# Weight splits moved between engines, late modulation rows moved behind the branches, and the output projection as plain fp32 products

## The chip, the cores and the metric

The kernel runs on the 8 cores of one Trainium2 chip. Each core computes 128 of the 1024 latent tokens from start to end and exchanges nothing with the others. The metric is the device time in microseconds (us) of the slowest core; it is to be small. A core has TensorE (PE, the matrix engine), VectorE (DVE), ScalarE (ACT), GpSimd (POOL) and SyncE (SP), which here issues the loads of the weights.

## The reference, cut to what matters

One layer of a diffusion backbone: four token mixers side by side (short convolution, neighbourhood attention, Hyena long convolution, Conformer convolution), each with its own output matrix, a gated sum of the four, an output projection `w_o`, and a SwiGLU feed-forward. All data are fp32. D_MODEL is 1024, D_FF 2816.

```python
def mixer(proj, attn, filt, ...):
    y_a = shortconv_branch(...); y_na = attn @ w_na_out
    y_hy = hyena_branch(...);    y_cf = conformer_branch(...)
    g = jax.nn.sigmoid(proj[..., OFF_G:])
    merged = g_0 * y_a + g_1 * y_na + g_2 * y_hy + g_3 * y_cf      # 1024 columns each
    return merged @ w_o

def swiglu(h, w_ffn_in, w_ffn_out):
    a, up = jnp.split(h @ w_ffn_in, 2, axis=-1)
    return (jax.nn.silu(a) * up) @ w_ffn_out

mx = (jax.nn.silu(c) @ w_mod[l] + b_mod[l])[:, None, :]
sh1, sc1, g1, sh2, sc2, g2 = jnp.split(mx, 6, axis=-1)
px = modulate(rmsnorm(x, g_norm1[l]), sh1, sc1) @ w_in[l]
x = x + g1 * run_mixer(px, attn_x, filt)
x = x + g2 * swiglu(modulate(rmsnorm(x, g_norm2[l]), sh2, sc2), w_ffn_in[l], w_ffn_out[l])
```

`g1` and `g2` are the two gates of the residuals; they are rows of 1024 numbers made from `silu(c)` and a part of `w_mod`.

## The kernel before

**Split products.** TensorE multiplies fp32 in two ways here. A plain product (`group`) takes fp32 on both sides. A split product (`group3`, `mm3`) writes each side as a high and a low part in a shorter format and adds three products: high by high, high by low, low by high. The high part of a weight chunk is a copy (`chunk_hi`, ScalarE, into one of `HI_SLOTS` tiles `raw_hi`); the low part is the chunk minus its high part (`raw_lo`, written over the chunk's own place), by VectorE (`chunk_lo`) or GpSimd. `splitter` says which: its two letters are the engines of the high and of the low part (`a`, `d`, `p`). GpSimd works through all chunks of kind `ap` in their order at the end of its program (line 594).

**Loads.** All weights come as chunks of 1 MB, in the order of the list `CHUNKS`. SyncE issues them strictly in this order (`chunk_load`, line 522), each into a slot of a ring that `ring_plan` plans: the slot whose chunk is used first, and SyncE waits until it is used (`freed`). `JOINS` and `LEAVES` add slots to the ring and take them out where other tiles use the memory, with extra waits in `chunk_load`. Chunks used by TensorE count one semaphore, `s_used`, in the order of use; `rank` gives the count to wait for.

**Stages around the change**, all written out by hand for each engine:

1. Head loop (8 heads). TensorE for each head: gate chunk 2h (four plain products of 512 columns), `values(h-1)`, `scores(h)`, gate chunk 2h+1, the turn of the weights, and `gate_strips`: four narrow products (32 columns of the stationary side) that add a chunk `row` to a row of `g1` or `g2`. Two chunks make half a gate. ScalarE copies such a row out (`strips_out`), TensorE sums it over partitions (`gate_row_sum`), and VectorE adds it to `modr` (`gate_row`). The strips lie in heads 1 to 7, the row sums in heads 2, 4 and 6 and behind the loop. GpSimd splits branch chunks 0 to 3.
2. Branch stage. `branch` is called for Z_A, Z_CF, Z_HY, Z_NA, two halves of 512 columns each (n = 0 to 7): twelve products of a split group into bank n mod 4. VectorE multiplies each half by its gate (`ytmp`) and adds it to `mrg` (lines 1701, 1702); `s_yev` counts the halves. Between them stand low parts of later chunks.
3. Output projection. `mrg` is turned (`s_mtr`), split into `mT_hi` and `mT_lo`, and multiplied by the four `wo` chunks in split groups, one 512-column half after the other. VectorE makes `x1` (residual) in two halves (lines 1727, 1728), ScalarE and VectorE its norm, VectorE `x1n` (line 1741); TensorE turns it, ScalarE applies scale and shift (`h2T`), VectorE splits it.
4. Feed-forward, 11 rounds of 256 hidden columns. TensorE for round i: `hidden(i, 0)` (12 products), `hidden_turn(i-1)`, `hidden(i, 1)`, `ffn_out(i-1)` (12 products). ScalarE: high part of `fi` 2i+2, `gT_hi` of i-1, high part of `fi` 2i+3, `sg` (the SiLU, which waits for `hidden(i, 1)`), high part of `fo` i. VectorE: low part of `fi` 2i+2, `gT_lo` of i-1, low part of `fi` 2i+3, `gh`. GpSimd: low part of `fo` i.

## Time and profile before

| | |
|---|---|
| Median of 3 runs | 619.39 us (619.36 to 622.83) |
| Profiled execution | 618.49 us; span of the slowest core (7) 616.7 us |
| Spans of the eight cores | 604.9 to 616.7 us |
| Busy share of the span | PE 89%, DVE 69%, ACT 35%, POOL 30% |
| Chain that ended last, by engine | PE 60%, DVE 21%, DMA 8%, issue 5%, ACT 4% |
| Read from HBM | 123.80 MB, 202 GB/s over the span |

The profile is one execution. The chain that ended last is followed back from the last instruction, at each step to what released it or to the instruction before it on its engine. "Granted clock" is TensorE's clock as a share of full speed: 1.00 is 2.4 GHz, 0.50 is 1.2 GHz. A busy TensorE is not TensorE at its peak, since its products are pipelined and their ends are modelled: two products that follow each other without a gap overlap in the rows. Spans of GpSimd are rough. The timelines give start and duration in us; a releaser in brackets is inferred from semaphores.

### The profile page before, as it was taken

The page shows a single profiled execution, that of the slowest core. Times are in us where ns is not written, and L with a number is a line of the kernel's source. Part 1 is how long each engine was busy: PE and PEld are TensorE (multiplying, and loading weights), DVE is VectorE, ACT ScalarE, POOL GpSimd, SP SyncE. Part 2 cuts the span into 40 slices and gives each one's busy share as a digit, 9 for nine tenths or more (in the row PEclk, how much of TensorE's full clock was granted, in tenths as well). Part 3 has the DMA queues.
Part 4 walks back from the last instruction along what each step waited for, and adds up shares of the span by engine and source line. Part 5 has one row for each costly group of instructions (what it writes and reads, how often), then busy time and mean ns, then how long its engine had stood idle before and what let it go on. Part 6 is the DMA issues. An engine that isn't in the chain of part 4 may idle for free.

```text
span 616.7 us, 6419 instructions; the slowest of 8 cores (604.9 to 616.7 us)
## 1 busy us (share of the span) xinstructions
PE 546.8 (89%) x2456; PEld 391.0 (63%) x2456; DVE 423.3 (69%) x612; ACT 217.5 (35%) x243; POOL 182.4 (30%) x88
## 2 busy tenths in 40 slices
PE   1467999998999999989997889999997759999996
PEld 0125778765768888758886455455475647777775
DVE  4788995897549989222799478832249785677674
ACT  2534520122120030222110134434374476667661
POOL 0000325212223533000445200081259212644641
PEclk9976999998999999989999989999999888999999
DMA  8994710033020320469851699988779696999800
GB/s 231 342 339 144 244 68 1 0 136 138 0 98 39 138 68 24 181 234 326 287 185 33 203 313 345 339 317 285 255 230 346 228 359 250 317 339 341 335 0 34
DMA packets 21120, 124.74 MB, mean 202 GB/s; under 512 B 2145, under 2 KB 4321, under 8 KB 7266
## 3 DMA queue, kind: packets, MB, share of 16 engines
q1 hardware_dynamic: 19072, 119.05, 55.7%
q10 hardware_dynamic: 2018, 5.29, 3.0%
q8 instruction: 19, 0.31, 0.2%
q14 instruction: 11, 0.09, 0.0%
HBM read 123.80 MB, written 0.52 MB: 202 GB/s over the span
## 4 chain that ended last, share of the span: by engine, by line
PE 60%; DVE 21%; DMA 8%; issue 5%; ACT 4%; SPq 1%; DVEq 0%; ACTq 0%
PE ps L704 11%; PE ps L706 10%; PE ps L705 10%; PE ps L775 9%; DMA mod_w<-in_w 4%; PE ps L822 4%; ACT raw_hi L1046 3%; DVE raw_lo L1683 3%; DVE mrg L1702 2%; PE ps L624 2%; PE ps L602 2%; DMA raw<-in_w 2%; PE ps L890 2%; PE ps L864 2%; DMA a_b<-in_bias 1%
## 5 line engine op out<-in xcount | busy, mean ns | idle before, releaser
L1683 DVE TENSOR_TENSOR raw_lo<-raw,raw_hi 128x2048 fp32r<-128x2048 f32 x27 | 76.1, 2817 | 26.4 <-ACT raw_hi L1046 26.3
L594 POOL TENSOR_TENSOR raw_lo<-raw,raw_hi 128x2048 fp32r<-128x2048 f32 x14 | 69.1, 4935 | 78.8 <-ACT raw_hi L1046 78.8
L1046 ACT ACTIVATE raw_hi<-raw 128x2048 fp32r<-128x2048 f32 x41 | 78.4, 1913 | 30.0 <-PE ps L706 30.0
L775 PE MATMUL ps<-raw,ho 128*128 128x512 f32 x144 | 67.6, 613 | 2.3 <-DMA raw<-in_w 2.3
L704 PE MATMUL ps<-h_hi,whi 128*128 128x512 f32 x128 | 55.0, 430 | 4.6 <-DVE h_lo L1375 4.6
L548 POOL TENSOR_TENSOR zero<-zero 128x1 f32<-128x1 f32 x14 | 4.6, 330 | 172.9 <-PE ps L706 172.9
L822 PEld LDWEIGHTS ps<-ho,raw 128*128 128x128 f32 x384 | 47.2, 190 | 10.0 <-issue 10.0
L822 PE MATMUL ps<-ho,raw 128*128 128x130 f32 (+1 forms) x384 | 48.0, 283 | 5.9 <-DVE x L1573 3.3
L775 PEld LDWEIGHTS ps<-raw,ho 128*128 128x128 f32 x144 | 26.8, 194 | 39.1 <-issue 34.3
L706 PE MATMUL ps<-h_hi,wlo 128*128 128x512 f32 x128 | 50.4, 394 | 0.0
L705 PE MATMUL ps<-h_lo,whi 128*128 128x512 f32 x128 | 50.4, 394 | 0.0
L704 PE MATMUL ps<-whi,h_hi 128*128 128x512 f32 x112 | 44.2, 395 | 0.4 <-DVE o L1462 0.4
L567 POOL TENSOR_TENSOR accb<-accb,pb 128x1024 f32<-128x1024 f32 x7 | 22.4, 3205 | 74.2 <-DVE pb L1585 74.2
L706 PE MATMUL ps<-whi,h_lo 128*128 128x512 f32 x112 | 43.6, 389 | 0.0
L705 PE MATMUL ps<-wlo,h_hi 128*128 128x512 f32 x112 | 43.6, 389 | 0.0
L704 PE MATMUL ps<-raw_hi,h_hi 128*128 128x512 f32 x88 | 36.2, 412 | 1.9 <-DVE h_lo L1747 1.9
L1046 ACT ACT_TABLE_LOAD x28 | 35.9, 1283 | 3.0 <-PEq L1941 1.7
L551 POOL TENSOR_TENSOR wlo<-raw,whi 128x1024 fp32r<-128x1024 f32 x14 | 36.3, 2591 | 1.2
L706 PE MATMUL ps<-raw_hi,h_lo 128*128 128x512 f32 x88 | 35.1, 399 | 0.0
L705 PE MATMUL ps<-raw_lo,h_hi 128*128 128x512 f32 x88 | 35.0, 398 | 0.0
L704 PEld LDWEIGHTS ps<-h_hi,whi 128*128 128x128 f32 x128 | 24.5, 192 | 14.3 <-issue 7.8
L1601 DVE SCALAR_TENSOR_TENSOR cfo<-cfm,v_sb,cfo 128x128 f32<-128x128 f32 x120 | 32.2, 345 | 0.1
(255 smaller groups left out, 1052.1 us busy)
## 6 DMA issues: line engine op xcount, KB each, us to landing
raw<-in_w SPq DMA_DIRECT2D x99, 1024.0 KB, 8.0
mod_w<-in_w SPq DMA_DIRECT2D x8, 1024.0 KB, 28.9
xr<-in_xc SPq DMA_DIRECT2D x8, 512.0 KB, 13.9
a_b<-in_bias ACTq DMA_DIRECT2D x8, 320.0 KB, 9.8
xr<-in_xc SPq DMA_DIRECT2D x1, 1024.0 KB, 11.4
modr<-in_gbias ACTq DMA_DIRECT2D x1, 1024.0 KB, 15.0
ho<-in_xc SPq DMA_DIRECT2D x1, 632.0 KB, 14.1
xo_t<-in_xown ACTq DMA_DIRECT2D x1, 512.0 KB, 10.5
```

The lines of the kernel that those rows point to most:

```text
L551: nc.gpsimd.tensor_tensor(wlo[:, s % 2, :], part, whi[:, s % 2, :].bitcast(F32), ALU.subtract).then_inc(s_split, 1)
L567: nc.gpsimd.tensor_tensor(accb[:, :, :], accb[:, :, :], pb[:, j % 2, :, :], ALU.add).then_inc(s_pim, 1)
L594: nc.gpsimd.tensor_tensor(raw_lo[SLOT[WHERE[kind, i]]][:, :], place[:, :], hi_place(kind, i)[:, :].bitcast(F32), ALU.subtract).then_inc(s_ ...
L602: return nc.tensor.transpose(o, x, ident)
L704: mmul(o, a_hi, b_hi, start=start, stop=False)
L705: mmul(o, a_hi, b_lo, start=False, stop=False)
L706: return mmul(o, a_lo, b_hi, start=False, stop=stop)
L775: mm = mmul(o, x[:, k0 + k, :], place[:, k * width:(k + 1) * width], start=start and k == 0, stop=stop and k == n - 1)
L822: mm = mmul(o, place[:, (KT * j + k) * P:(KT * j + k + 1) * P], ho[:, k, t0:t0 + width], start=k == 0, stop=k == KT - 1)
L1046: return nc.scalar.activation(o, i, f, **kw)
L1601: own.mark(stt(out=o, in0=x, scalar=wj, in1=o, op0=ALU.mult, op1=ALU.add))
L1683: tt(raw_lo[SLOT[WHERE[kind, i]]][:, :], place[:, :], hi_place(kind, i)[:, :].bitcast(F32), ALU.subtract).then_inc(s_lod, 1)
```

## The change

1. Order of the loads: the chunks `row` 4 to 7 leave the head loop's part of `CHUNKS`. `row` 4 is loaded behind branch 7, `row` 5 to 7 behind `wo` 3 and ahead of `fi` 0. The ring changes with it: slot 5 moves from 68 KB to 160 KB and joins at `wo` 0, slot 13 joins at `own` 4 and leaves at gate 10. In the new plan `row` 5, 6, 7 and `fi` 0 take the slots of branch 4, 5, 6 and 7, `fi` 1 that of `row` 4, `fi` 2 that of `wo` 0.
2. Strips 4 to 7 and row sums 2 and 3 go from the head loop to the output projection and the feed-forward, with their evictions and sums into `modr`.
3. Splits: the odd branch chunks get their low part from VectorE instead of GpSimd; GpSimd keeps the `fo` chunks. A fifth tile `raw_hi` is added. Branch 4's parts are made ahead of the branch loop, branch 5's at n = 0, 6's at n = 2, 7's at n = 3, `fi` 0's at n = 4, `fi` 1's and 2's ahead of `x1`.
4. Output projection: no splits. `mrg`'s halves are turned and copied (`mT`), and four groups of four plain products follow, ordered so that the first two need only the first half of `mT`; the `wo` chunks are laid out for it.
5. `x1n` is made in two halves, each with its own wait.

```diff
@@ -62,11 +62,12 @@
...
         CHUNKS += [("row", 0), ("row", 1)]
-    if _h >= 2:
+    if _h in (2, 3):
         CHUNKS += [("row", _h)]
...
         CHUNKS += [("branch", 0), ("branch", 1)]
-CHUNKS += [("branch", j) for j in range(2, 8)] + [("wo", j) for j in range(4)] + [("fi", 0), ("fi", 1)]
+CHUNKS += [("branch", j) for j in range(2, 8)] + [("row", 4)] + [("wo", j) for j in range(4)]
+CHUNKS += [("row", j) for j in range(5, 8)] + [("fi", 0), ("fi", 1)]
 for _i in range(1, FG):
@@ -75,18 +76,18 @@
...
 SPLIT_KINDS = ("u", "kv")
-OWN_SPLIT = [c for c in CHUNKS if c[0] in ("branch", "wo", "fi", "fo")]
-HI_SLOTS = 4
+OWN_SPLIT = [c for c in CHUNKS if c[0] in ("branch", "fi", "fo")]
+HI_SLOTS = 5
 MOD_KB = (116, 124, 80, 88, 96, 104, 140, 148)
 MOD_COLS = (D, D + HALF, 0, HALF)
-RAW_KB = (132, 140, 148, 80, 88, 68, 116, 124, 185, 20, 28, 177, 40, 48)
+RAW_KB = (132, 140, 148, 80, 88, 160, 116, 124, 185, 20, 28, 177, 40, 48)
 SLOTS = 3
 JOINS = {("own", 2): 10, ("own", 3): 8, ("own", 8): 9, ("row", 0): 3, ("row", 1): 4, ("gate", 4): 12,
-         ("gate", 5): 13, ("gate", 10): 5, ("branch", 0): 11,
-         ("branch", 6): 6, ("branch", 7): 7, ("wo", 0): 8, ("fi", 3): 9, ("fo", 0): 10}
-LEAVES = {("gate", 1): 8, ("gate", 2): 9, ("gate", 6): 10, ("gate", 8): 12, ("row", 4): 13, ("branch", 1): 11}
+         ("own", 4): 13, ("branch", 0): 11,
+         ("branch", 6): 6, ("branch", 7): 7, ("row", 4): 8, ("wo", 0): 5, ("fi", 3): 9, ("fo", 0): 10}
+LEAVES = {("gate", 1): 8, ("gate", 2): 9, ("gate", 6): 10, ("gate", 8): 12, ("gate", 10): 13, ("branch", 1): 11}
 Z_A, Z_CF, Z_NA, Z_HY = range(4)
@@ -154,7 +155,7 @@
...
         return "pp"
-    return "ap" if kind == "fo" and i < FG - 1 or kind in ("branch", "wo") and i % 2 else "ad"
+    return "ap" if kind == "fo" and i < FG - 1 else "ad"
 def split_rank(kind, i, part):
@@ -227,7 +228,7 @@
...
         raw_lo = [at(f"raw_lo{i}", kb, [P, CH], F32R) for i, kb in enumerate(RAW_KB)]
-        raw_hi = [at(f"raw_hi{i}", kb, [P, CH], F32R) for i, kb in enumerate((96, 104, 40, 48))]
+        raw_hi = [at(f"raw_hi{i}", kb, [P, CH], F32R) for i, kb in enumerate((96, 104, 40, 48, 68))]
         f_h = at("f_h", 156, [P, NLAG])
@@ -279,8 +280,7 @@
...
         xo_t = at("xo_t", 193, [P, D])
-        mT_hi = at("mT_hi", 56, [P, KT, P], F32R)
-        mT_lo = at("mT_lo", 60, [P, KT, P], F32R)
+        mT = at("mT", 56, [P, KT, P])
         h2T = at("h2T", 0, [P, KT, P])
@@ -509,9 +508,10 @@
...
                     sp.wait_ge(s_pim, NBLK - 1)
-                elif CHUNKS[n] == ("gate", 10):
-                    sp.wait_ge(s_inv, 1)
+                elif CHUNKS[n] == ("wo", 0):
+                    sp.wait_ge(s_aot, 1)
+                    sp.wait_ge(s_zcf, NB)
                 elif CHUNKS[n] == ("branch", 6):
@@ -898,13 +898,15 @@
...
                     pe.wait_ge(s_csl, 1)
-                if kh == 0 and g:
+                if kh == 0 and 0 < g < 3:
                     pe.wait_ge(s_rtaken, g)
-                strips(bank(7), place, kh).then_inc(s_used, 1)
+                strips(bank(7 if g < 3 else 2), place, kh).then_inc(s_used, 1)
             def gate_row_sum(g):
                 pe.wait_ge(s_rcp, g + 1)
+                if g == 3:
+                    pe.wait_ge(s_rtaken, 3)
                 mmul(bank(7), ones, lrow2[g % 2][:, :], start=True, stop=True).then_inc(s_rsum, 1)
@@ -936,7 +938,7 @@
...
                 scores(h)
-                if h in (2, 4, 6):
+                if h in (2, 4):
                     gate_row_sum(h // 2 - 1)
@@ -945,7 +947,7 @@
...
                     gate_strips(0)
-                if h:
+                if 0 < h < 4:
                     gate_strips(h)
@@ -964,7 +966,6 @@
...
             pe.wait_ge(s_zlop, 1)
-            gate_row_sum(3)
             branch(Z_A)
@@ -980,26 +981,36 @@
             branch(Z_NA)
-            for half in range(2):
+            def merged_turn(half):
...
                     c = 4 * half + k
-                    mm = turn(bank(6 + half)[:, k * P:(k + 1) * P], mrg[:, c * P:(c + 1) * P])
+                    mm = turn(bank(MERGE_BANK[half])[:, k * P:(k + 1) * P], mrg[:, c * P:(c + 1) * P])
                 mm.then_inc(s_mtr, 1)
+            def merged_out(i):
+                kh, half = divmod(i, 2)
+                pe.wait_ge(s_mT, kh + 1)
+                group(bank(4 + half), mT, "wo", i, 4, start=kh == 0, stop=kh == 1, k0=4 * kh).then_inc(s_used, 1)
+            merged_turn(0)
+            gate_strips(4)
+            merged_out(0)
+            merged_turn(1)
+            for i in range(1, 4):
+                merged_out(i)
+            for m in range(5, 8):
+                gate_strips(m)
             for half in range(2):
-                for kh in range(2):
-                    pe.wait_ge(s_mTlo, kh + 1)
-                    mm = group3(bank(4 + half), mT_hi, mT_lo, "wo", 2 * half + kh, 4, start=kh == 0, stop=kh == 1,
-                                k0=4 * kh)
-                    mm.then_inc(s_used, 1)
-            pe.wait_ge(s_x1n, 1)
-            for half in range(2):
+                pe.wait_ge(s_x1n, half + 1)
                 for k in range(4):
...
                 mm.then_inc(s_h2tr, 1)
+            gate_row_sum(2)
             def hidden(i, kh):
@@ -1011,6 +1022,8 @@
...
                 pe.wait_ge(s_gh, i + 1)
+                if i == 0:
+                    pe.wait_ge(s_rcp, 4)
                 if i >= 2:
@@ -1037,6 +1050,8 @@
...
                     ffn_out(i - 1)
+                if i == 1:
+                    gate_row_sum(3)
             hidden_turn(FG - 1)
@@ -1066,7 +1081,7 @@
...
                     act.wait_ge(s_rsum, g - 1)
-                copy(lrow2[g % 2][:, :], bank(7)).then_inc(s_rcp, 1)
+                copy(lrow2[g % 2][:, :], bank(7 if g < 3 else 2)).then_inc(s_rcp, 1)
             def row_out(g):
@@ -1190,7 +1205,7 @@
...
                     act.dma_start(modr[:, :, :], gbias).then_inc(s_gb, 16)
-                if h % 2:
+                if h in (1, 3):
                     strips_out(h // 2)
@@ -1204,26 +1219,25 @@
...
                 copy(hi_place(kind, i)[:, :], place[:, :]).then_inc(s_hia, 1)
+            act.wait_ge(s_inv, 1)
+            chunk_hi("branch", 4)
             act.wait_ge(s_ln, 1)
...
             copy(z_hi[Z_CF][:, :, :], z[Z_CF][:, :, :]).then_inc(s_zcfhi, 1)
-            chunk_hi("branch", 4)
+            chunk_hi("branch", 5)
             act.wait_ge(s_aot, 1)
             copy(z_hi[Z_NA][:, :, :], bank(4)).then_inc(s_zna, 1)
-            for i in range(5, 8):
+            for i in range(6, 8):
                 chunk_hi("branch", i)
-            for i in range(3):
-                chunk_hi("wo", i)
+            chunk_hi("fi", 0)
             for half in range(2):
                 act.wait_ge(s_mtr, half + 1)
-                copy(mT_hi[:, 4 * half:4 * half + 4, :], bank(6 + half)).then_inc(s_mT, 1)
-            chunk_hi("wo", 3)
-            chunk_hi("fi", 0)
-            chunk_hi("fi", 1)
-            chunk_hi("fi", 2)
+                copy(mT[:, 4 * half:4 * half + 4, :], bank(MERGE_BANK[half])).then_inc(s_mT, 1)
+            for i in range(1, 4):
+                chunk_hi("fi", i)
             rsqrt(rs[:, 2:3], vcol("eps"), 1)
@@ -1232,11 +1246,13 @@
...
             func(rs[:, 2:3], rs[:, 1:2], ACT.Abs_reciprocal_sqrt).then_inc(s_r2, 1)
-            chunk_hi("fi", 3)
+            strips_out(2)
             for k in range(KT):
...
+            strips_out(3)
             def hidden_turned(i):
@@ -1648,7 +1664,7 @@
...
                        ALU.mult).then_inc(s_zhy, 1)
-                if h in (2, 4, 6):
+                if h in (2, 4):
                     gate_row(h // 2 - 1)
@@ -1683,6 +1699,7 @@
...
                    ALU.subtract).then_inc(s_lod, 1)
+            chunk_lo("branch", 4)
             dve.wait_ge(s_zcfhi, 1)
@@ -1702,32 +1719,25 @@
...
                 if n == 0:
-                    gate_row(3)
-                    chunk_lo("branch", 4)
+                    chunk_lo("branch", 5)
                 if n == 1:
...
                        ALU.subtract).then_inc(s_znalo, 1)
-                if n == 3:
-                    chunk_lo("branch", 6)
-                if n == 5:
-                    chunk_lo("wo", 0)
-            for half in range(2):
-                dve.wait_ge(s_mT, half + 1)
-                tt(mT_lo[:, 4 * half:4 * half + 4, :], bank(6 + half).rearrange("p (c t) -> p c t", c=4),
-                   mT_hi[:, 4 * half:4 * half + 4, :].bitcast(F32), ALU.subtract).then_inc(s_mTlo, 1)
-            chunk_lo("wo", 2)
-            chunk_lo("fi", 0)
+                if n in (2, 3):
+                    chunk_lo("branch", 4 + n)
+                if n == 4:
+                    chunk_lo("fi", 0)
+            chunk_lo("fi", 1)
+            chunk_lo("fi", 2)
             dve.wait_ge(s_xown, 16)
...
                 t = slice(half * HALF, (half + 1) * HALF)
-                dve.wait_ge(s_used, rank(WHERE["wo", 2 * half + 1], read_by_pe))
+                dve.wait_ge(s_used, rank(WHERE["wo", 2 + half], read_by_pe))
                 own.done(tt(ytmp[:, t], bank(4 + half), modr[:, half, :], ALU.mult))
                 tt(x1[:, t], ytmp[:, t], xo_t[:, t], ALU.add).then_inc(s_x1, 1)
-                if half == 0:
-                    chunk_lo("fi", 1)
             dve.wait_ge(s_ss2, 1)
@@ -1738,8 +1748,9 @@
...
             dve.wait_ge(s_x1, 2)
-            ts(x1n[:, :], x1[:, :], rs[:, 2:3], None, ALU.mult).then_inc(s_x1n, 1)
-            chunk_lo("fi", 2)
+            for half in range(2):
+                t = slice(half * HALF, (half + 1) * HALF)
+                ts(x1n[:, t], x1[:, t], rs[:, 2:3], None, ALU.mult).then_inc(s_x1n, 1)
             for half in range(2):
@@ -1758,6 +1769,8 @@
...
                 chunk_lo(*(("fi", 2 * i + 3) if i + 1 < FG else ("fo", i)))
+                if i in (0, 2):
+                    gate_row(2 + i // 2)
                 dve.wait_ge(s_sil, i + 1)
@@ -1775,6 +1788,7 @@
 COL_BANK = (7, 7, 2, 3)
+MERGE_BANK = (6, 2)
 FILTER_BANK = (4, 0, 4, 0)
@@ -1829,7 +1843,7 @@
...
         elif kind == "wo":
-            c = _rows(w_o[:, i // 2 * HALF:(i // 2 + 1) * HALF], 4 * h, 4)
+            c = _rows(w_o[:, h * HALF:(h + 1) * HALF], 4 * (i // 2), 4)
         elif kind == "fi":
```

## Rows read from the trace of the kernel before

**Rows 1.** busy time by stretch: PE, PEld, DVE, ACT, POOL, TensorE clock, DMA share, GB/s
```profile
460.00:470.00 10.00, 10.00 (x46) 8.24 (x46) 9.56 (x7) 7.83 (x5) 6.96 (x2) 1.00 0.98 310
470.00:480.00 10.00, 5.73 (x19) 4.25 (x18) 9.93 (x4) 2.26 (x3) 8.74 (x2) 0.83 1.01 386
560.00:580.00 20.00, 18.68 (x81) 14.75 (x82) 14.81 (x11) 14.27 (x12) 9.55 (x2) 1.00 0.99 352
```
**Rows 2.** chain of waits, end of the head loop: start us, us, engine, tile, line
```profile
446.17 3.63 PE ps L775 x8
450.56 1.00 PE ps L624 x8
451.56 1.71 PE ps L890 x14
453.26 0.91 PE ps L908 x2
```
**Rows 3.** timeline of ScalarE, last head: start us, us, operation, tiles, shapes
```profile
450.66 0.59 ACT L1046 ACTIVATE a_pt<-ps 128x512 f32<-128x512 f32 x1
```
**Rows 4.** timeline of VectorE, branch stage
```profile
463.63 4.18 DVE L1702 TENSOR_TENSOR mrg<-mrg,ytmp 128x512 f32<-128x512 f32 x1
481.61 2.29 DVE L1683 TENSOR_TENSOR raw_lo<-raw,raw_hi 128x2048 fp32r<-128x2048 f32 x1
485.99 0.69 DVE L1702 TENSOR_TENSOR mrg<-mrg,ytmp 128x512 f32<-128x512 f32 x1
```
**Rows 5.** timeline of GpSimd, branch stage
```profile
462.62 4.64 POOL L594 TENSOR_TENSOR raw_lo<-raw,raw_hi 128x2048 fp32r<-128x2048 f32 x1 [6.85 <-ACT raw_hi L1046]
```
**Rows 6.** timeline of TensorE, branch stage: two products twelve apart
```profile
465.43 0.39 PE L704 MATMUL ps<-raw_hi,z_hi 128*128 128x512 f32 x1
468.15 0.39 PE L704 MATMUL ps<-raw_hi,z_hi 128*128 128x512 f32 x1
```
**Rows 7.** SyncE weight loads issued from 453 to 454 us (branch 6, 7)
```profile
L522 SPq DMA_DIRECT2D raw<-in_w x2: 327/380/432, 453.3 to 453.7; - x2
DMA to landing us min/median/max: 6.7/8.1/9.6
```
**Rows 8.** weight load issued at 471.1 us (fi 2)
```profile
L522 SPq DMA_DIRECT2D raw<-in_w x1: 328/328/328, 471.1 to 471.1; - x1
DMA to landing us min/median/max: 13.1/13.1/13.1
```
**Rows 9.** weight load issued at 486.7 us (fi 3)
```profile
DMA to landing us min/median/max: 6.0/6.0/6.0
```
**Rows 10.** busy time in two single microseconds (columns of Rows 1)
```profile
487.00:488.00 1.00, 1.00 (x5) 0.98 (x5) 0.41 (x1) 0.11 (x1) 0.00 (x0) 0.50 0.00 0
490.00:491.00 1.00, 1.00 (x5) 0.81 (x5) 1.00 (x1) 0.29 (x1) 0.63 (x1) 1.00 1.10 434
```
**Rows 11.** timeline of VectorE, second half of x1
```profile
502.21 0.69 DVE L1728 TENSOR_TENSOR x<-ytmp,xo_t 128x512 f32<-128x512 f32 x1
```
**Rows 12.** timeline of TensorE, turns of x1n and first feed-forward product
```profile
505.58 1.97 PE L602 MATMUL ps<-m_sb,x1n 128*128 128x128 f32 x8 [5.78 <-DVE x1n L1741]
509.48 0.80 PE L704 MATMUL ps<-raw_hi,h_hi 128*128 128x512 f32 x1 [1.93 <-DVE h_lo L1747]
```
**Rows 13.** timeline of TensorE, first products of two neighbouring ffn_out
```profile
532.94 0.50 PE L704 MATMUL ps<-raw_hi,gT_hi 128*128 128x512 f32 x1 [0.41 <-DVE gT_lo L1752]
542.10 0.50 PE L704 MATMUL ps<-raw_hi,gT_hi 128*128 128x512 f32 x1 [0.45 <-DVE gT_lo L1752]
```
**Rows 14.** timeline of ScalarE in a feed-forward round
```profile
532.56 0.38 ACT L1046 ACTIVATE sg<-ps 128x256 f32<-128x256 f32 x1 [0.56 <-PE ps L706]
532.84 1.91 ACT L1046 ACTIVATE raw_hi<-raw 128x2048 fp32r<-128x2048 f32 x1
```
**Rows 15.** timeline of GpSimd and of VectorE in the same round
```profile
534.83 4.73 POOL L594 TENSOR_TENSOR raw_lo<-raw,raw_hi 128x2048 fp32r<-128x2048 f32 x1 [4.43 <-ACT raw_hi L1046]
...
538.00 3.71 DVE L1683 TENSOR_TENSOR raw_lo<-raw,raw_hi 128x2048 fp32r<-128x2048 f32 x1 [2.58 <-ACT raw_hi L1046]
```

More of the change, by code:

```diff
@@ L323, in layer_program @@
         s_znalo = sem("s_znalo")
-        s_mTlo = sem("s_mTlo")
         s_h2lo = sem("s_h2lo")
```

## Prediction

> **What bounds the kernel now.** I read, in this order, the cores' spans, the busy time by stretch, the chain of waits from the attention heads to the end, and the engines' timelines around it. All times are core 7's, the slowest. In the head loop TensorE never stops: the chain is its fp32 gate products, score products, strips (four 32-column products that make a late modulation row) and row sums [rows 2]. In the branch stage the chain goes to VectorE. The add `mrg`, 0.69 us when alone, took 4.18 us; GpSimd's `raw_lo` began at 462.62, took 4.64, and the add ended 0.55 us behind it [rows 4, 5]. So a VectorE operation that reads two SBUF tensors stands still until a running GpSimd one is over. This happens three times, TensorE falls to 5.73 us busy in ten [rows 1], and `mrg` is whole only at 486.68 [rows 4]. Loads fill the DMA engines from 453 us on [rows 1]. In the feed-forward a round is 9.16 us, start to start of `ffn_out` [rows 13], and the same lock is in it: VectorE's `raw_lo` started at 538.00, took 3.71 instead of 2.29, and ended 2.2 us after GpSimd's (534.83 plus 4.73) [rows 4, 15].
>
> **The change, step by step.** Sums are against the profiled execution (span 616.7, time 618.49 us); the median of the runs shown is 619.39, 0.90 higher.
>
> Head loop. Strips 4 to 6 and row sum 2 leave it: 3 x 1.00 + 0.91 = 3.9 us [rows 2]. Strips 7 stood between the last weight turn (ended 450.56) and `values(7)`, which needs ScalarE's copy `a_pt`, ready at 451.25 [rows 3]: of its 1.00 only 0.3 is won. `values(7)` ends 4.2 us earlier, at 449.1, and row sum 3 no longer stands behind it, so branch A starts 5.1 us earlier. Slots for the gate loads are as far ahead as before; nothing waits for them.
>
> Branch stage. The odd weight splits go from GpSimd to VectorE: 2.29 us each [rows 4], no lock left, and branch 4 is split ahead of the loop. TensorE's eight groups cost 2.72 each [rows 6] and end at about 471.5 instead of 482.5. Had VectorE only this to do, `mrg` would be whole at 473.7: 13 us won.
>
> It has more. After the fifth half of `mrg` (n = 4, done at 467.5) VectorE now runs `chunk_lo("fi", 0)`, which needs ScalarE's high part, which needs the load of `fi` 0. That load is now the eleventh behind the wait for `values(7)`: branch 6 and 7, row 4, four `wo`, rows 5 to 7, `fi` 0; its slot is branch 7's. Before, the same queue's first landed at 453.3 + 6.7 = 460.0 [rows 7], its ninth at 471.1 + 13.1 = 484.2 [rows 8]: 3.03 us apiece, the DMA engines full. The new first lands 4.3 earlier, at 455.7, the eleventh ten intervals later: 486.0. No slot holds this queue up (branch 7 is used at 471.5, more than a landing ahead). The bounds are the rates of the two stretches: 310 GB/s is 3.38 us for a load (489.5), 386 GB/s is 2.72 (482.9) [rows 1]; I take the mean that the queue itself showed. The Trainium skill (DMA: Bandwidth & Descriptors, Measured) gives a core about 358 GB/s when both cores of a memory pair stream; by that a load is 2.93 us and `fi` 0 lands at 485.0, 1.0 us off the sum.
>
> Then high part 1.91 [rows 14] to 488.0, low part 2.29 to 490.3, and the three halves of `mrg` left, each twice 0.69 and gaps, 1.45: 491.8, 493.2, 494.7. The last half is 8.0 us later than before (486.68), with TensorE idle from 471.5 to 493.2.
>
> Output projection. Sixteen fp32 products replace 48: a group of four is 3.63 us, as for a gate chunk [rows 2], against 2.72. The clock fell to half in each gap of 4 us and came back after about 3 to 4 us of work (0.50 at 487, 1.00 at 490) [rows 10]; I charge that to the first work: turns 1.1, strips 4 at 1.9, `wo` 0 at 4.3, to 500.6. Second turns 0.4, three groups 10.9: 512.0. Strips 5 to 7 follow beside VectorE's work, hidden. `x1`: the load of `fi` 2 waits until `wo` 0 is used, lands 6.0 later [rows 9], its two parts end at 510.8, and VectorE then makes both halves of `x1` by 513.8, against 502.21 + 0.69 = 502.90 [rows 11]: 10.9 us later. Here the late row loads do not cost; the place of the low part ahead of `x1` costs 0.3.
>
> To the first feed-forward product: 6.58 us before (509.48) [rows 12], now 5.5: the half `x1n` gives 0.35, and its turns, 1.97 for eight at the half clock [rows 12], give 0.7. Row sum 2 fills an idle wait. Start: 519.3. No gap of 4 us precedes it, so the half clock of before goes too (about ten products, 2 us). Four groups of 2.72 and a turn end at 530.3; `ffn_out(0)`, row sum 3 (0.95), two groups and a turn at 539.6.
>
> Feed-forward rounds. The fifth `hi` slot lets ScalarE make the high part of the next round's chunk without waiting for `fo`. But it does so behind that of `fo`, and GpSimd's low part of `fo` starts first. The path is: last hidden product used, `sg`, high part of `fo` (532.84, 1.91), GpSimd 534.83 to 539.56, VectorE 2.27, `gT_lo`, `ffn_out` at 542.10 [rows 13 to 15]: 9.73 us from that product, every piece of it kept. So a round stays 9.16, and the fifth slot is worth nothing; if the lock were not what ends it, up to the 0.6 us by which 9.16 exceeds three groups, a turn and the restart would come back in each of nine rounds, 5 us. The Trainium skill (SBUF, SBUF: two separate sides) says of this pair of engines that whichever starts first has the port for its whole instruction; by that rule the later one cannot gain from being ready sooner, and 3.71 against 2.29 agrees. `ffn_out(2)` starts at 539.6 + 9.7 = 549.3 against 542.10: 7.2 later, kept to the end. The row evictions (0.6 ScalarE) and sums into `modr` (0.69 VectorE) lie in idle time of these engines; if their cover goes, 2.6 us in all. The loads run at 3 us (352 GB/s) [rows 1], three to a round; `fi` 6, needed near 533, lands near 525.
>
> Sum: 618.49 + 7.2 = 625.7 for such an execution; against the median, 619.39 + 7.2 = 626.6. I forecast 626.5, its own range 623 to 631 (the load's bounds -3.1 and +3.5, the clock 1 either way).
>
> **Rivals.** (a) The fifth slot does shorten the rounds: -5, net +2, 621.5. For it: VectorE's wait is shown as one for `raw_hi`. Against: both `raw_lo` ends match GpSimd's end. Chance 0.13. (b) Faster: `fi` 0 does not hold VectorE, because the loads go far quicker or the low part is not on `mrg`'s path. Then `mrg` is whole at 473.7, `wo` ends at 488.5, the feed-forward starts near 497 and the end is 12 us earlier: 607.5. It decides if `fi` 0's high part is there by 467.5, so the load by 465.6, 1.0 us a load. Against: no row is below 2.7. Chance 0.07. (c) The queue is slower still: with all cores loading eleven in a row instead of nine, 3.6 us a load puts `fi` 0 at 491.7 and the late `fi` 1 to 3 push `x1` by another 2: 634. For it: 310 GB/s while others load too. Chance 0.08. The forecast has 0.72.
>
> **Numbers.** A measurement tells about 1% (6.2 us, so 625.6) from no change. The forecast's range straddles it: 0.52 of its 0.72 slower, 0.20 within. With (c): slower 0.60; with (a): within 0.33; (b) faster 0.07. Range 620.5 to 632: it takes in (a), leaves out (b) and half of (c).
>
> **What would show it.** VectorE idle some 20 us behind the fifth `mrg`, released by ScalarE's `raw_hi` and that by a load; TensorE idle 471 to 493; `mrg`'s adds all 0.69; the first `ffn_out` intervals 9 to 10 us, then 9.16. An idle of VectorE under 12 us there, or rounds of 8.6, would prove me wrong.

## Result: 1.5% slower, by the load that the forecast named

The changed kernel took 628.09 us (median of 4 runs, 626.88 to 630.07) beside 619.76 us for the kernel before in the same session (619.36 to 622.83, 4 runs): ratio 1.0151, 95% interval [1.0110, 1.0192]. The forecast was 626.5 us, range 620.5 to 632. The profiled execution took 629.03 us, its slowest core (6) 627.2. Some executions, of whatever kernel, have a lower granted clock on the cores of one die and are longer (one of e5's four below took 691.33 us, one of e11's 652.09): ratios with an interval leave them out, while e1 to e4, which have no other executions, and e11, which has two, are compared by medians alone.

Cores' spans and mean granted clock, after:

```profile
core 0: 612.5 us, clock 0.969
core 1: 620.5 us, clock 0.964
core 2: 624.8 us, clock 0.957
core 3: 615.1 us, clock 0.964
core 4: 615.2 us, clock 0.967
core 5: 622.8 us, clock 0.961
core 6: 627.2 us, clock 0.933
core 7: 622.2 us, clock 0.936
```

Two things lie in these lines. Every core is later, so the cost is in the program. And cores 6 and 7 had a lower clock than the others, of which more below; which core comes last, and by how much, changes from one execution to the next. For this reason I compare means over the eight cores from here on.

Timeline of VectorE, core 6, branch stage and projection (start us, us, engine, line, operation, shapes; in brackets the idle time ahead and who ended it):

```profile
460.36 0.69 DVE L1719 TENSOR_TENSOR mrg<-mrg,ytmp 128x512 f32<-128x512 f32 x1
482.75 2.29 DVE L1699 TENSOR_TENSOR raw_lo<-raw,raw_hi 128x2048 fp32r<-128x2048 f32 x1 [21.69 <-ACT raw_hi L1061]
485.68 0.69 DVE L1719 TENSOR_TENSOR mrg<-mrg,ytmp 128x512 f32<-128x512 f32 x1
...
488.58 0.69 DVE L1719 TENSOR_TENSOR mrg<-mrg,ytmp 128x512 f32<-128x512 f32 x1
498.69 2.29 DVE L1699 TENSOR_TENSOR raw_lo<-raw,raw_hi 128x2048 fp32r<-128x2048 f32 x1 [9.42 <-ACT raw_hi L1061]
503.40 2.29 DVE L1699 TENSOR_TENSOR raw_lo<-raw,raw_hi 128x2048 fp32r<-128x2048 f32 x1 [2.42 <-ACT raw_hi L1061]
...
507.65 0.69 DVE L1740 TENSOR_TENSOR x<-ytmp,xo_t 128x512 f32<-128x512 f32 x1
```

The adds that took 4.18 us [rows 4] take 0.69, so the wait for GpSimd is gone. In its place VectorE stands still for 21.69 us between the fifth half of `mrg` (the first add shown) and the three that are left. The chain of waits of the same core says what it stands for:

```profile
465.50 15.23 DMA raw<-in_w
480.73 0.02 issue
480.75 1.92 ACT raw_hi L1061
...
482.75 2.29 DVE raw_lo L1699
...
488.99 1.87 PE ps L624 x8
490.86 3.91 PE ps L775 x8
494.77 0.02 issue
494.79 0.33 SPq L522
495.11 0.04 issue
495.16 9.65 DMA raw<-in_w
504.81 0.02 issue
504.83 1.92 ACT raw_hi L1061
```

A load, ScalarE's high part of `fi` 0, VectorE's low part, and only then the adds. Then the same pattern twice more. The slot of `wo` 0 comes free at 494.79; the load of `fi` 2, issued into it at once, lands at 501.44, 6.65 us later, and its two parts hold `x1`: the low part is the one at 503.40 above, with 2.42 us of idle time ahead of it. The load of the chain, issued 0.37 us behind it and 9.65 us on its way, is that of `fi` 3; its high part holds ScalarE ahead of the norm of `x1`. ScalarE on the same core, the high parts of `fi` 2 and `fi` 3:

```profile
501.46 1.91 ACT L1061 ACTIVATE raw_hi<-raw 128x2048 fp32r<-128x2048 f32 x1 [2.86 <-DMA raw<-in_w]
504.83 1.92 ACT L1061 ACTIVATE raw_hi<-raw 128x2048 fp32r<-128x2048 f32 x1 [1.46 <-DMA raw<-in_w]
```

The busy time by stretch shows TensorE's side (columns as in [rows 1]; core 6):

```profile
470.00:480.00 10.00, 0.00 (x0) 0.00 (x0) 0.00 (x0) 0.00 (x0) 0.00 (x0) 0.50 0.97 374
480.00:490.00 10.00, 2.13 (x12) 0.92 (x12) 6.35 (x7) 2.51 (x2) 0.00 (x0) 0.50 0.00 1
```

From 470 to 480 no engine computes while the DMA engines are 0.97 busy at 374 GB/s. Before, the same ten microseconds had VectorE at 9.93 [rows 1].

Means over the eight cores of the two profiled executions, in us from the span's start:

| | before | after | difference |
|---|---|---|---|
| first gated product (`mrg` from the bank) | 450.7 | 446.5 | -4.2 |
| last add of `mrg` ends | 480.2 | 487.9 | +7.7 |
| first product of the feed-forward | 502.8 | 513.4 | +10.6 |
| first `ffn_out` | 517.15 | 524.88 | +7.7 |
| nine rounds from there | 81.85 | 83.94 | +2.1 |

On cores 0 to 5 the nine rounds took 82.4, 0.6 more than before; the rest of the 2.1 comes from cores 6 and 7. Where a core stands in its span differs between two executions (the first row is -13.3 on core 7 and -0.6 on core 6), so distances within a span say more than these differences.

### The profile page after: what moved, and what is told of

Same layout as the page of the kernel before. It is cut to its first block, busy times and chain, and to the rows that moved or that the text cites. A ratio compares the mean times of both kernels' runs of the same rounds, so it can differ in the third digit from the quotient of the medians.

```text
span 627.2 us, 6368 instructions; the slowest of 8 cores (612.5 to 627.2 us)
## 1 busy us (share of the span) xinstructions
PE 552.5 (88%) x2440; PEld 394.8 (63%) x2440; DVE 417.0 (66%) x611; ACT 208.2 (33%) x239; POOL 159.9 (25%) x84
## 4 chain that ended last, share of the span: by engine, by line
PE 68%; DVE 13%; DMA 12%; ACT 2%; issue 2%; SPq 2%; DVEq 0%; ACTq 0%
PE ps L704 14%; PE ps L706 14%; PE ps L705 14%; PE ps L775 8%; DMA raw<-in_w 6%; DMA mod_w<-in_w 5%; PE ps L822 4%; PE ps L602 2%; PE ps L890 2%; PE ps L864 2%; PE ps L624 2%; DMA a_b<-in_bias 1%; DVE macc L1449 1%; DVE z L1585 1%; PE ps L679 1%
## 5 line engine op out<-in xcount | busy, mean ns | idle before, releaser
L1699 DVE TENSOR_TENSOR raw_lo<-raw,raw_hi 128x2048 fp32r<-128x2048 f32 x27 | 83.2, 3083 | 53.5 <-ACT raw_hi L1061 52.7
L1061 ACT ACTIVATE raw_hi<-raw 128x2048 fp32r<-128x2048 f32 x37 | 69.8, 1910 | 32.4 <-DMA raw<-in_w 32.4
L594 POOL TENSOR_TENSOR raw_lo<-raw,raw_hi 128x2048 fp32r<-128x2048 f32 x10 | 46.7, 4672 | 125.6 <-ACT raw_hi L1061 125.6
L775 PE MATMUL ps<-raw,ho 128*128 128x512 f32 x144 | 65.8, 600 | 1.6 <-DMA raw<-in_w 1.6
L822 PEld LDWEIGHTS ps<-ho,raw 128*128 128x128 f32 x384 | 48.9, 196 | 10.0 <-issue 10.0
L822 PE MATMUL ps<-ho,raw 128*128 128x130 f32 (+1 forms) x384 | 49.7, 289 | 5.9 <-DVE x L1589 3.3
L704 PE MATMUL ps<-whi,h_hi 128*128 128x512 f32 x112 | 44.2, 395 | 0.4 <-DVE o L1478 0.4
L567 POOL TENSOR_TENSOR accb<-accb,pb 128x1024 f32<-128x1024 f32 x7 | 22.4, 3204 | 72.0 <-DVE pb L1601 72.0
L704 PE MATMUL ps<-raw_hi,h_hi 128*128 128x512 f32 x88 | 39.5, 449 | 0.3 <-DVE h_lo L1758 0.3
L706 PE MATMUL ps<-raw_hi,h_lo 128*128 128x512 f32 x88 | 37.7, 428 | 0.0
L705 PE MATMUL ps<-raw_lo,h_hi 128*128 128x512 f32 x88 | 37.7, 428 | 0.0
L704 PEld LDWEIGHTS ps<-h_hi,whi 128*128 128x128 f32 x128 | 24.3, 190 | 13.3 <-issue 5.6
## 6 DMA issues: line engine op xcount, KB each, us to landing
xo_t<-in_xown ACTq DMA_DIRECT2D x1, 512.0 KB, 11.1
```

What stands on the lines that cost most here:

```text
L567: nc.gpsimd.tensor_tensor(accb[:, :, :], accb[:, :, :], pb[:, j % 2, :, :], ALU.add).then_inc(s_pim, 1)
L594: nc.gpsimd.tensor_tensor(raw_lo[SLOT[WHERE[kind, i]]][:, :], place[:, :], hi_place(kind, i)[:, :].bitcast(F32), ALU.subtract).then_inc(s_ ...
L704: mmul(o, a_hi, b_hi, start=start, stop=False)
L705: mmul(o, a_hi, b_lo, start=False, stop=False)
L706: return mmul(o, a_lo, b_hi, start=False, stop=stop)
L775: mm = mmul(o, x[:, k0 + k, :], place[:, k * width:(k + 1) * width], start=start and k == 0, stop=stop and k == n - 1)
```

## Experiments

There were three sessions: runs e1 to e4 on one chip (kernel before: 629.18 us), e5 to e8 and e9 to e12 on another (626.57 and 625.40 us). On both chips the granted clock in the feed-forward was mostly 0.81, so their times are not those of the first pair: ratios go to the kernel before of the same session, stages are read as distances in a trace. In e1 to e4, as in the kernel before beside them, cores 4 to 7 had a mean clock of 0.90 to 0.92 and cores 0 to 3 one of 0.92 to 0.96. In the table, "add" and "product" are the means over eight cores of the time from the first gated product to the end of the last add, and to the first product of the feed-forward; "rounds" is the mean sum of the nine intervals behind the first `ffn_out`.

| kernel | time us | ratio | add | product | rounds |
|---|---|---|---|---|---|
| before (e6) | 626.57 | 1 | 29.8 | 52.3 | 85.8 |
| change (e5) | 637.63 | 1.017 | 42.0 | 67.5 | 86.6 |
| e1, parts of `fi` 0 behind the loop | 627.73 | 0.998 | 21.2 | 53.4 | 86.1 |
| e2, and the other `fi` parts late | 623.30 | 0.991 | 21.3 | 47.2 | 86.6 |
| e3, `fi` 0 loaded ahead of rows 5 to 7 | 633.61 | 1.007 | 32.9 | 58.4 | 86.4 |
| e4, one load more | 644.11 | 1.024 | 44.7 | 70.5 | 86.9 |
| e7, before with odd low parts on VectorE | 617.57 | 0.985 | 23.0 | 45.4 | 86.2 |
| e8, before with unsplit projection | 624.60 | 0.998 | 27.5 | 50.4 | 85.5 |
| e9, change with four slots | 636.85 | 1.016 | 37.2 | 62.7 | 86.1 |
| e10, e7 and e8 together | 620.61 | 0.991 | 22.4 | 46.0 | 86.0 |
| e11, rows 4 to 7 late in the rounds | 619.01 | 0.990 | 21.2 | 43.7 | 90.4 |
| e12, e11 with `fo` low parts on VectorE | 617.58 | 0.987 | 21.3 | 44.2 | 88.6 |

The theory (A) is the forecast's: VectorE waits in the branch stage's adds for `fi` 0's load, whose time is set by its place in the queue. Its rivals: the unsplit projection is what costs; or the adds are held by something else.

**The dose of loads (e1, e3, e4).** e1 takes the wait out of the adds, e3 shortens it, e4 makes it longer.

```
e1:  -            chunk_hi("fi", 0)        (ScalarE, ahead of the mT copies; now behind them)
     -                if n == 4:
     -                    chunk_lo("fi", 0)
     +            chunk_lo("fi", 0)         (VectorE, behind the loop)
e3:  -CHUNKS += [("row", j) for j in range(5, 8)] + [("fi", 0), ("fi", 1)]
     +CHUNKS += [("fi", 0)] + [("row", j) for j in range(5, 8)] + [("fi", 1)]
     +READ_AT[WHERE["fi", 0]] = WHERE["row", 7] + 0.5     (for the plan of the ring)
e4:  +                if CHUNKS[n] == ("row", 5):
     +                    sp.dma_start(spare[:, :], w[n]).then_inc(s_spare, 16)
     +            act.wait_ge(s_spare, 16)                (ScalarE, behind the norm)
```

> The changed kernel with one edit: both parts of fi 0 (ScalarE's high part, VectorE's low part) are made behind the branch stage, the high part behind the two copies mT. Theory A (the wait for fi 0's load inside the mrg loop is what costs): VectorE's idle of about 21 us behind the fifth half of mrg goes, mrg is whole some 20 us earlier; but the low parts of fi 0, 1 and 2 still stand ahead of x1, so x1 waits for fi 2's load, and the end is 11 to 15 us earlier than the changed kernel's 628.1: 613 to 617, ratio to the kernel before 0.990 to 0.996. Theory B (the loss is the plain fp32 products of the output projection and the half clock behind the stage): the wait only moves to another place, within 3 us of 628.

> The changed kernel with fi 0 loaded ahead of rows 5 to 7 instead of behind them; the program order of all engines is that of the changed kernel. Theory A with the queue as its size: fi 0 lands three loads of 3.03 us earlier, VectorE's idle falls from 21.7 to about 12.5 us, the end is 8 to 10 us earlier, 618 to 620, ratio 0.998 to 1.002. Rival: it is branch 7's use that releases fi 0's load and not the queue ahead of it, or the wait is hidden: under 3 us.

> The changed kernel with one load of 1 MB more, into memory that nothing reads, issued ahead of row 5 and so ahead of fi 0. Theory A: fi 0 lands 3.0 us later, VectorE's idle is about 24.7 us, the end 2.5 to 3.5 us later: 630.6 to 631.6. Rival (the queue has room, the use of branch 7 decides): no change of the idle, end within 1 us.

VectorE's low part of `fi` 0 on core 0, timelines of e3, e4, the change again (e5), and e1:

```profile
480.77 2.29 DVE L1700 TENSOR_TENSOR raw_lo<-raw,raw_hi 128x2048 fp32r<-128x2048 f32 x1 [13.52 <-ACT raw_hi L1062]
```

```profile
483.98 2.29 DVE L1704 TENSOR_TENSOR raw_lo<-raw,raw_hi 128x2048 fp32r<-128x2048 f32 x1 [24.30 <-ACT raw_hi L1065]
```

```profile
486.79 2.29 DVE L1699 TENSOR_TENSOR raw_lo<-raw,raw_hi 128x2048 fp32r<-128x2048 f32 x1 [21.66 <-ACT raw_hi L1061]
```

```profile
481.55 2.29 DVE L1698 TENSOR_TENSOR raw_lo<-raw,raw_hi 128x2048 fp32r<-128x2048 f32 x1 [15.46 <-ACT raw_hi L1061]
```

On this core three loads fewer ahead of `fi` 0 take 8.1 us from the idle time, one more adds 2.6: 2.7 us a load. The means over eight cores are 12.9, 24.6 and 21.9 us (e3, e4, e5): 11.7 us between e3 and e4, which lie four loads apart on one chip, 2.9 us a load. The run differs by 10.5 us, the mean span of cores 0 to 3, which kept the higher clock, by 11.8: nearly all of it reaches the end. That is (A) in numbers, and neither rival of the two expectations gives this slope: the one had under 3 us, the other none. The distances from the change were forecast less well. e3 has a ratio of 1.007, outside its 0.998 to 1.002, and is 0.010 below the change (6.5 us) where 8 to 10 us were expected; e4 is 0.006 above it (4 us) where 2.5 to 3.5 were. Both comparisons go from one chip to another; the one from e3 to e4 does not.

In e1 the adds are over 20.8 us sooner than in the change, but the wait is not gone: it now stands ahead of `x1`, 15.46 us of it, and the product of the feed-forward comes 14.1 us sooner, 1.1 later than before. The ratio 0.998 lies 1 to 5 us above what I had written down. Theory B's "within 3 us of 628" fits the time alone, and by chance: it was meant against the change, whose ratio of 1.017 would be 640 us on this chip, 12 us more than e1. Taking the wait out of the adds alone brings the change back to the kernel before, not below it.

**The whole queue of parts late (e2).** The low part of `fi` 0 between the halves of `x1`, those of `fi` 1 and 2 behind `x1n` and `h2`, the high parts of `fi` 2 and 3 behind `h2T`.

```
            (VectorE)                                  (ScalarE)
     if half == 0:                                     for i in range(2):   # was 4
+        chunk_lo("fi", 0)                                 chunk_hi("fi", i)
 ...                                                   ... h2T ...
+    chunk_lo("fi", 1)   # behind x1n                 +for i in range(2, 4):
+    chunk_lo("fi", 2)   # behind h2                  +    chunk_hi("fi", i)
```

> As the run before, and besides fi 0's low part stands between the two halves of x1, fi 1's behind x1n, fi 2's behind h2, and ScalarE makes the high parts of fi 2 and 3 behind h2T, so that no load but fi 0's can hold x1. Theory A: x1 is done about 12 us earlier than in the kernel before, rounds stay 9.16 us: 606 to 610, ratio 0.979 to 0.985. Theory B: no faster than the kernel before, 619 or more. If the loads bind (three rows and the wo chunks ahead of fi 0): 612 to 616, with TensorE idle ahead of the first feed-forward products.

Faster than before by 5.9 us, less than the 9 to 13 of theory A. The ratio 0.991 is that of the third outcome of the expectation, in which the loads bind. VectorE on core 0:

```profile
483.52 0.69 DVE L1736 TENSOR_TENSOR ytmp<-ps,modr 128x512 f32<-128x512 f32 x1 [11.32 <-PE ps L775]
487.38 2.29 DVE L1700 TENSOR_TENSOR raw_lo<-raw,raw_hi 128x2048 fp32r<-128x2048 f32 x1 [2.44 <-ACT raw_hi L1061]
```

The first half of `x1` now waits for TensorE; the second, at 489.59, for the parts of `fi` 0. Behind it the norm waits for another load, that of `fi` 1, whose high part stands ahead of it on ScalarE. The chain of waits on the same core (1.28 us is ScalarE's next instruction, a table load ahead of the norm), and TensorE's late strips and the turns of `x1n`:

```profile
472.16 16.79 DMA raw<-in_w
488.98 1.91 ACT raw_hi L1061
490.91 1.28 ACT L1061
```

```profile
487.32 2.78 PE L624 MATMUL ps<-raw,csp 128*32 128x512 f32 x24
495.38 1.97 PE L602 MATMUL ps<-m_sb,x1n 128*128 128x128 f32 x8 [5.27 <-DVE x1n L1752]
```

From the last add to the feed-forward's product are 26.0 us, against 22.5 before (e6), although `x1` no longer stands behind three loads. The late strips 5 to 7 are not what costs: behind them TensorE is idle on every core, for 1.9 to 6.4 us. On every core the table load starts as soon as the high part of `fi` 1 is made. So two loads of the same queue still hold `x1` and its norm. How the 3.5 us divide between them, strips 4 and the longer unsplit products (0.4 to 1.2 us: e8 against before 22.9 to 22.5, e10 against e7 23.6 to 22.4) was not measured.

**The parts of the change, put on the kernel before (e5 to e8, e10).** e7 moves the odd low parts to VectorE, nothing else; e8 makes the projection unsplit, nothing else; e10 does both.

```
e7:  -    return "ap" if kind == "fo" and i < FG - 1 or kind in ("branch", "wo") and i % 2 else "ad"
     +    return "ap" if kind == "fo" and i < FG - 1 else "ad"
     +    chunk_lo("branch", 5)  # n == 1     chunk_lo("branch", 7)  # n == 4
     +    chunk_lo("wo", 1), chunk_lo("wo", 3)  # beside chunk_lo("wo", 2)
e8:  -    mm = group3(bank(4 + half), mT_hi, mT_lo, "wo", ...)
     +    mm = group(bank(4 + half), mT, "wo", ...)
```

> The change itself, timed beside the kernel before on this chip, so that the other runs have both ends. Every theory: 1.010 to 1.020 of the kernel before; VectorE idle for about 21.5 us behind the fifth add of the head loop, first product of the feed-forward some 10 us later than before on the same core, intervals of the output products 9.1 to 9.2 us where the granted clock is 0.97 to 1.00 and about 9.7 us where it is 0.81.

> The kernel before, for its trace on this chip: intervals of its output products. If the 9.16 us rounds belong to the work of the other engines, they stay 9.16 us at a clock of 0.97 to 1.00 and grow to about 9.7 us on cores at 0.81; if the change brought the 0.81 with it, no core of this run shows it.

> The kernel before, with nothing changed but the engine of the odd low parts of branch and output-projection weights: VectorE in place of GpSimd, so that nothing of GpSimd's runs beside the adds of the head loop. Theory A (the long adds of 4.2 us are VectorE waiting for GpSimd's subtraction of SBUF tiles): all sixteen adds take 0.69 us, the last is done 5 to 6 us earlier, and the whole is faster by 5 to 6 us, ratio about 0.990 to 0.992. Rival (the long adds come from something else in the head loop, or the four extra subtractions of 2.3 us on VectorE eat the gain): the last add within 1 us of before, ratio 0.998 to 1.003.

> The kernel before, with only its output projection changed, to unsplit products (no parts of these weights and of the merged rows are made); splits, slots and load order stay. Theory A (the projection's splits cost VectorE and GpSimd some 2.6 us ahead of the last add, the unsplit products cost TensorE 0.9 us more for each group, of which about 1.6 us lie on the path): within 1 us of before to 2.5 us faster, ratio 0.996 to 1.002. Rival (the unsplit products are what made the changed kernel slower): ratio 1.008 or more.

> The kernel before with both edits of the two last runs of their kind: odd low parts of the branch weights on VectorE and the output projection as unsplit products, so the half of the change that needs no new load order. Theory A (both edits take from the same seconds, GpSimd's subtractions of the projection's parts beside the adds): the sum is less than the two gains of 9.0 and 2.0 us, 8 to 11 us faster than before, ratio 0.982 to 0.987. Rival 1 (they add, or more, since VectorE has two subtractions fewer behind the adds): 0.980 or less. Rival 2 (the longer unsplit products give part back once the adds are early): 0.988 to 0.992.

e5: ratio 1.0173 [1.0146, 1.0201], as expected; its first product of the feed-forward is 12.7 us later than in e6, a little more than the 10 expected. e7: 0.9850 [0.9822, 0.9878]. e8: 0.9979 [0.9959, 0.9999]. e10: 0.9906 [0.9871, 0.9941]. VectorE on core 0 in the kernel before (e6), and then in e7:

```profile
464.18 3.76 DVE L1702 TENSOR_TENSOR mrg<-mrg,ytmp 128x512 f32<-128x512 f32 x1
...
468.70 5.09 DVE L1702 TENSOR_TENSOR mrg<-mrg,ytmp 128x512 f32<-128x512 f32 x1
...
476.75 4.32 DVE L1702 TENSOR_TENSOR mrg<-mrg,ytmp 128x512 f32<-128x512 f32 x1
```

```profile
460.03 0.69 DVE L1702 TENSOR_TENSOR mrg<-mrg,ytmp 128x512 f32<-128x512 f32 x1
...
461.48 0.69 DVE L1702 TENSOR_TENSOR mrg<-mrg,ytmp 128x512 f32<-128x512 f32 x1
...
465.13 0.69 DVE L1702 TENSOR_TENSOR mrg<-mrg,ytmp 128x512 f32<-128x512 f32 x1
```

Three adds of 3.76, 5.09 and 4.32 us become 0.69 when GpSimd has nothing to do beside them: 11.1 us less. VectorE pays 2.29 back for each of the four parts it has taken over, two of them ahead of the last add: 11.1 - 4.6 = 6.5. Measured, that add is 6.9 us sooner, the feed-forward's first product 7.0, and the whole 9.0. I had expected 5 to 6 and a ratio of 0.990 to 0.992, so the gain came out larger than forecast; the two microseconds that the end has over the product are not explained by the rounds (86.2 against 85.8), and since one profiled execution stands for each, I leave them open. The long adds are the wait for GpSimd: shown. The unsplit projection alone costs nothing (-2.0 us; its low parts are gone from GpSimd and VectorE, and the last add is 2.3 us sooner), so the rival that it makes the change slow has fallen. On top of e7 it costs: 3.5 us between the two ratios, with intervals that just overlap (0.9878 and 0.9871), and 0.6 us at the first product. So e10 came out as the second rival of its expectation, not as the theory: with GpSimd out of the way, the projection's parts delayed no add by much (the last is 0.6 us sooner without them), and the longer products were left, 1.2 us from the last add to the feed-forward. The rest of the 3.5 us is open.

**The fifth slot (e9).**

```
-HI_SLOTS = 5
+HI_SLOTS = 4
```

> The changed kernel with four slots for high parts in place of five (the high part of fi 0 goes back behind the last copies of the merged rows), nothing else moved out of its round. Theory A (the feed-forward's rounds are set by other work, not by the number of slots): output products 9.1 to 9.2 us apart at a granted clock of 0.97 to 1.00, 9.6 to 9.8 us at 0.81, as in the change. Ahead of them the low part of fi 0 has its high part later but its wait for the load is gone from the head loop, so the last add comes early and x1 is held instead: whole kernel 0.999 to 1.008 of the kernel before, that is up to 8 us below the change. Rival (the fifth slot is what the rounds gain by): rounds 0.3 us or more longer than in the change, and the whole slower than the change.

This is the whole of the edit: `fi` 0's parts stayed where the change has them, so the sentences of the expectation on a wait gone from the loop, and its 0.999 to 1.008, describe an edit that was not in the kernel. What it tells is the part on slots. Ratio 1.0164 [1.0117, 1.0212] beside 1.0173: no difference; the rounds 86.1 beside 86.6 us, no longer for having four slots. The clock was mostly 0.81 in both, where TensorE's own work fills the round, so for a clock of 1.00 this run says nothing; there it is the first pair that tells, 9.16 us with four slots (before) and with five (the change). TensorE on core 0 in the branch stage:

```profile
457.28 0.50 PE L704 MATMUL ps<-raw_hi,z_hi 128*128 128x512 f32 x1 [3.29 <-DVE z_lo L1704]
```

In the change no such gap is there. With one slot fewer the second branch starts later, the first gated product is 4.9 us later behind `values(7)`, VectorE's idle time in the adds on core 0 is 16.66 instead of 21.66, and the last add ends at 492.8 instead of 492.6 us of the span (means over eight cores). Five microseconds lost ahead of a wait for a load cost nothing: the wait shortens by as much. The same reading holds the other way for what the change won from GpSimd: its shorter adds only made this wait longer. It does not hold for the 4 us of the head loop, since the queue itself begins there: on core 6 of the changed kernel `values(7)` ends at 443.14 us, and the first of the eleven loads is issued at 443.17.

**The late rows in the rounds (e11, e12).** On e1: the loads, strips and sums of gate rows 4 to 7 go into rounds 7 and 9 of the feed-forward, so that `fi` 0 comes seventh and not eleventh. e12 also takes the low parts of `fo` from GpSimd.

```
e11: -CHUNKS += [("branch", j) for j in range(2, 8)] + [("row", 4)] + [("wo", j) for j in range(4)]
     -CHUNKS += [("row", j) for j in range(5, 8)] + [("fi", 0), ("fi", 1)]
     +CHUNKS += [("branch", j) for j in range(2, 8)] + [("wo", j) for j in range(4)] + [("fi", 0), ("fi", 1)]
     +    if _i in (7, 9):
     +        CHUNKS += [("row", _i - 3), ("row", _i - 2)]
e12: -    return "ap" if kind == "fo" and i < FG - 1 else "ad"
     +    return "ad"
     +                if i + 1 < FG:
     +                    chunk_lo("fo", i)
```

> The changed kernel with the parts of fi 0 made behind the head loop, and all four gate rows 4 to 7 loaded and used late in the feed-forward (rounds 7 and 9), so that fi 0's load is seventh after the branch weights' in the queue and not eleventh. Theory A (what the change lost it lost to fi 0's load, 3 us for each 1 MB load ahead of it, and the feed-forward's rounds have room for 4 MB more late in it): the first product of the feed-forward 10 us earlier than before, ratio 0.980 to 0.988. Rival (the late rows cost in their rounds what they save ahead of them: four turns of TensorE of 1.0 us each and four loads): ratio 0.990 to 0.998, with rounds 7 to 10 visibly longer than the ones ahead.

> The run above with the low parts of the fo weights on VectorE in place of GpSimd, so that no instruction of GpSimd's stands beside VectorE's in the feed-forward. If the lock between the two engines sets the rounds: output products 8.5 to 8.6 us apart where the granted clock is 0.97 to 1.00, 3 to 6 us off the whole against the run above. If TensorE's own work sets them where its clock is 0.81: 9.6 to 9.8 us there as before, and nothing gained. If the loads set them: 9.1 to 9.2 us at either, and nothing gained.

The first product is 8.6 us (e11) and 8.1 us (e12) nearer to the first gated product than before, 9.9 and 10.2 us sooner in the span. The end is 6.4 and 7.8 us sooner (e12: 0.9867 [0.9822, 0.9911]; for e11 there is no interval). e12 is 1.4 us faster than e11, less than the 3 to 6 expected. Nearly half of e11's gain is given back in the rounds: intervals seven and nine are 11.5 and 10.7 us where those of before are 9.6 and 8.6, 4.6 us over nine rounds. The first product came as the theory had it, and the rival was right about the rounds. Busy time by stretch, core 0 of e11 and then of e12, a round each at the same granted clock:

```profile
523.50:533.10 9.60, 9.24 (x39) 7.28 (x38) 7.74 (x5) 6.50 (x7) 4.59 (x1) 0.90 1.01 351
```

```profile
526.10:535.20 9.10, 9.10 (x39) 7.52 (x38) 7.38 (x6) 6.18 (x5) 0.00 (x0) 0.90 0.99 339
```

With GpSimd at work TensorE misses 0.36 us in such a round; without it TensorE is busy throughout, and the round is 9.10 us for 9.60. At 0.81 the rounds are 9.72 us in both where TensorE is busy throughout; on cores 0 to 3 of e11, where it is not, they go to and fro between 9.6 and 9.8. So the wait for GpSimd is part of a round when the clock is up, TensorE's own work sets it when the clock is down, and the loads do not set it down to 9.1 us. No run shows a round of e12 at a steady clock of 1.00, so the 8.5 us expected there stay open.

The fastest version is e7, the kernel before with one line and four calls changed: 617.57 us beside 626.57, and 20 us faster than the change on the same chip. e12 is level with it (0.9867 and 0.9850, intervals overlap).

## Why the prediction was right, and where it was off

**Head loop.** Forecast: `values(7)` ends 4.2 us sooner and branch A starts 5.1 sooner. Means over eight cores: 4.6 and 5.1; over cores 0 to 5, 3.7 and 4.2. Right within what two single executions can tell, and shown in the trace alone.

**GpSimd's wait gone.** Forecast: all adds 0.69; measured so. In the change the gain was unseen, as the forecast said; e7 shows it by itself, 6.9 us at the last add.

**`fi` 0's load.** Forecast: VectorE idle some 20 us, released by ScalarE and that by a load; measured 21.69. Forecast of the last add: +8.0 us; measured +7.7. A load was priced at 3.03 us in the sum and was cheaper: on core 6 the first of the eleven was issued at 443.2 and landed 7.9 us later, the eleventh at 480.73, 2.96 us apiece; and 2.9 at its user between e3 and e4 (2.7 on core 0): within the bounds given (2.72 to 3.38) and a little under the term. The Trainium skill (DMA: Bandwidth & Descriptors, Measured) has a core at about 358 GB/s when both of a pair stream; the ten microseconds shown above ran at 374 GB/s, which agrees within 5%.

**Projection to `x1`.** Forecast: `wo` 0 in 4.3 us, `x1` whole 19.1 us after the last add. Measured on core 6: 3.91 us, and 508.34 - 489.27 = 19.1. The terms missed by little and against each other: from the last add, `wo` 0 was used after 5.5 us and not 5.9, the load of `fi` 2 took 6.65 us and not the 6.0 of [rows 9], and `x1` followed its low part in 2.7 us and not 3.0.

**To the first product.** Forecast +9.8 us, measured +10.6. Here one step failed: from `x1` to the product the forecast had 5.5 us, 1.1 less than before, and the means are 6.5 before and 6.6 after. The half `x1n` gained 0.3 of its 0.35 and the turns 0.4 of their 0.7, but the norm, which started 0.03 us behind the second half of `x1` before, now starts 0.8 us behind it (0.3 to 1.3 over the cores): ScalarE is late from the load and the high part of `fi` 3, which the forecast did not have ahead of the norm. The earlier steps were 0.3 us better than forecast, so the sum hides a part of this.

**First rounds.** Forecast: first `ffn_out` +6.5, then 9.3, 9.7, and 9.16 from there. Measured: +7.7, then on cores 0 to 5 9.61, 9.31 and 9.16: the two long intervals came in the other order, with the same sum. Sum for the end: forecast +7.2, measured +8.3 by the medians. The missing 1.1 is there at the first `ffn_out`: the norm above, and 0.4 us in the first groups of products. The forecast let the half clock go there because no idle time of 4 us stood ahead; on core 6 TensorE was idle for 3.03 us ahead of the turns of `x1n`, and the granted clock was 0.50 from 512 to 515 us all the same. Before, too, it had fallen to 0.50 at 487 us behind idle times of only 2.67 and 0.79 us.

**Rounds stay 9.16.** Right on cores 0 to 5. The lock in the round is seen as forecast, on core 0 of the change: GpSimd from 539.67 for 4.91 us to 544.58, VectorE's own part from 541.43, and it ends 2.15 us behind GpSimd:

```profile
541.43 5.30 DVE L1699 TENSOR_TENSOR raw_lo<-raw,raw_hi 128x2048 fp32r<-128x2048 f32 x1 [0.99 <-ACT raw_hi L1061]
546.66 0.41 DVE L1763 TENSOR_TENSOR gT_lo<-ps,gT_hi 128x256 fp32r<-128x256 f32 x1
```

The 3.71 us of before [rows 15] have become 5.30, because with the fifth slot VectorE starts its part 1.76 us behind GpSimd's and no longer 3.17, and GpSimd's takes 0.2 longer; it ends no sooner, 2.15 us behind GpSimd's in both. The Trainium skill (SBUF — State Buffer, SBUF: two separate sides) has the one of the two engines that starts first hold the port for its whole instruction, and these rows agree; rival (a), by which the slot shortens the rounds, has fallen.

**What the forecast had not.** The granted clock of 0.81 on cores 6 and 7, which made the first interval 10.75 and the rest 9.72. It lengthened the slowest core of that one execution; the two whose cores were all at 0.953 to 0.969 took 626.88 and 627.14. What the forecast called hidden was hidden: strips 5 to 7 end before TensorE is needed again in the change and in e2. Rivals (b) and (c) did not come: the loads' price was 2.7 to 3.0 us, neither 1.0 nor 3.6.
